# Compressed probabilities in three fp32r parts, one transpose and one matmul a head, and later tiles at other SBUF offsets

## The edit

Instead of GpSimd, VectorE multiplies the compressed probabilities by their shares, right after it has made the shares. It writes three columns groups for each half of the tokens: the high part, the rest, and the high part again. One transpose of 112 columns brings both halves to PSUM (rows 0 to 47 and 64 to 111), ScalarE copies each into its own columns of `prob_ct`, whose other rows stay zero. The compressed values stand in the same 112 rows as high, high and low part, so one fp32r matmul of 112 rows and 256 columns gives the product to the accuracy of the two parts. The values are made in this form once, ahead of the attention (one slot later than before). `hid` is half as large, and `f_lead` and `ya_lead`, 32 bytes a partition each, are gone, so `o_hl`, `f_hl`, `ya_hl` and all tiles behind them start at a multiple of 64 bytes in a partition; before, they started 32 bytes off one.

```diff
+PART, PARTS, HALF_ROWS = 16, 3, 64
+STACK = HALF_ROWS + PARTS * PART
...
-        v_c = sb("v_c", [NC, GROUPS, DH], scope=s1)
-        v_cg = sb("v_cg", [NC, DH], scope=s1)
+        v_c = sb("v_c", [STACK, GROUPS, DH], F32R, scope=s1)
+        v_cg = sb("v_cg", [STACK, DH], F32R, scope=s1)
...
-        hid = sb("hid", [P, 2, 2, GROUPS * NC], scope=s1)
+        hid = sb("hid", [P, 2, GROUPS * NC], scope=s1)
...
-            prob_ct = sb("prob_ct", [NC, S], scope=s1c)
+            prob_hl = sb("prob_hl", [P, P], scope=s1c)
+            prob_ct = sb("prob_ct", [STACK, S], F32R, scope=s1c)
+
+            hid_v = [prob[f][:, 0:GROUPS * STACK] for f in range(2)]
...
-        f_lead = sb("f_lead", [P, 8], scope=s2)
...
-        ya_lead = sb("ya_lead", [P, 8], scope=s3)
...  GpSimd, group():
-                for b, t, lo, w in ((1, 0, O_SEL, P), (1, 1, O_SEL + P, S), (0, 0, O_CMP, NC),
-                                    (0, 1, O_CMP + 16, NC), (2, 0, O_WIN, P), (2, 1, O_WIN + P, S)):
+                for b, t, lo, w in ((1, 0, O_SEL, P), (1, 1, O_SEL + P, S), (2, 0, O_WIN, P), (2, 1, O_WIN + P, S)):
...  ScalarE, take_pt():
             a(prob_t[:, 0, :], m[2][:, 0:TRI], ACT.Copy)
-            a(prob_ct[:, 0:P], m[2][0:NC, TRI:BLK], ACT.Copy)
-            a(prob_t[:, 1, :], m[3][:, 0:TRI], ACT.Copy)
-            a(prob_ct[:, P:S], m[3][0:NC, TRI:BLK], ACT.Copy).then_inc(pt_ready, 1)
+            for t in range(TT):
+                rows_t = slice(t * HALF_ROWS, t * HALF_ROWS + PARTS * PART)
+                a(prob_ct[rows_t, t * P:(t + 1) * P], m[2][rows_t, TRI:BLK], ACT.Copy)
+            a(prob_t[:, 1, :], m[3][:, 0:TRI], ACT.Copy).then_inc(pt_ready, 1)
...  VectorE, compressed():
-            v.tensor_copy(v_c[:, :, :].rearrange("p g d -> p (g d)"), m[1][0:NC, :]).then_inc(kvc_ready, 1)
+            v_all = v_c[:, :, :].rearrange("p g d -> p (g d)")
+            v.memset(prob_hl[:, :], 0.0)
+            own.link(v.tensor_copy(v_all, m[1][0:STACK, :]))
+            for t in range(TT):
+                low = slice(t * HALF_ROWS + 2 * PART, t * HALF_ROWS + 3 * PART)
+                last = tt(v_all[low, :], m[1][low, :], v_all[low, :], ALU.subtract)
+            last.then_inc(kvc_ready, 1)
...  VectorE, make_share(), behind the shares:
+            dve.wait_ge(share_ready, head + 1)
+            if not (isinstance(gi, int) and head == 0):
+                dve.wait_ge(pt_done, head)
+            by_half = "p (t k) -> p t k"
+            pr_c = prob[n % 2][:, O_CMP:O_CMP + 2 * PART].rearrange(by_half, t=TT)[:, :, 0:NC]
+            own_share = share[n % 2][:, 0, :].unsqueeze(2).to_broadcast([P, TT, NC])
+            part = [prob_hl[:, :].rearrange(by_half, t=TT)[:, :, c * PART:c * PART + NC].bitcast(F32R) for c in range(PARTS)]
+            tt(part[0], pr_c, own_share, ALU.mult)
+            tt(part[2], pr_c, own_share, ALU.mult)
+            own.link(tt(pr_c, pr_c, own_share, ALU.mult))
+            tt(part[1], pr_c, part[0].bitcast(F32), ALU.subtract).then_inc(parts_ready, 1)
...  TensorE, transposes():
             pe.wait_ge(probs_ready, gi * HPG + (n + 1))
+            pe.wait_ge(parts_ready, gi * HPG + (n + 1))
...
-            tr(m[2][0:NC, TRI:BLK], pr[:, O_CMP:O_CMP + NC], ident[:, :])
-            tr(m[3][0:NC, TRI:BLK], pr[:, O_CMP + 16:O_CMP + 16 + NC], ident[:, :]).then_inc(pt_done, 1)
+            tr(m[2][0:STACK, TRI:BLK], prob_hl[:, 0:STACK], ident[:, :]).then_inc(pt_done, 1)
```

More of the change, by code:

```diff
@@ L286, in program @@
     scores_done, masked, exps_done = sem("scores_done"), sem("masked"), sem("exps_done")
-    share_ready, probs_ready = sem("share_ready"), sem("probs_ready")
+    share_ready, probs_ready, parts_ready = sem("share_ready"), sem("probs_ready"), sem("parts_ready")
     pt_done, pt_ready, o_done, o_ready = sem("pt_done"), sem("pt_ready"), sem("o_done"), sem("o_ready")
@@ L448, in _ @@
         load_bias(0)
+        g.memset(prob_ct[:, :].bitcast(F32), 0.0)
         group(0, first=True)
@@ L996, in hidden @@
             dve.wait_ge(hid_done, 1)
-            v.tensor_copy(hid[:, :, :, :].rearrange("p n f c -> p (n f c)"),
-                          m[2][:, 0:4 * GROUPS * NC]).then_inc(hid_copied, 1)
+            for f in range(2):
+                cleared = v.memset(hid_v[f], 0.0)
+            own.link(cleared)
+            for f in range(2):
+                o = (2 + f) * GROUPS * NC
+                for t in range(TT):
+                    rows_v = hid_v[f].rearrange("p (g r) -> p g r", g=GROUPS)[:, :, t * HALF_ROWS:t * HALF_ROWS + PARTS * PART]
+                    v.tensor_copy(rows_v.rearrange("p g (c k) -> p g c k", c=PARTS)[:, :, :, 0:NC],
+                                  m[2][:, o:o + GROUPS * NC].rearrange("p (g k) -> p g k", g=GROUPS).unsqueeze(2)
+                                  .to_broadcast([P, GROUPS, PARTS, NC]))
+            v.tensor_copy(hid[:, :, :].rearrange("p f c -> p (f c)"), m[2][:, 0:2 * GROUPS * NC]).then_inc(hid_copied, 1)
         def compressed():
@@ L1069, in _ @@
         q_scale = DH ** -0.5
-        take_block(Pos(C_Q), B_Q, B_Q, NO_CROSS_Q, q_t[:, :, ::-1], MIX, q_scale, extras={3: hidden, 5: compressed})
+        take_block(Pos(C_Q), B_Q, B_Q, NO_CROSS_Q, q_t[:, :, ::-1], MIX, q_scale, extras={3: hidden, 6: compressed})
         take_block(Pos(C_Q + NB), B_Q + 2, B_Q, NO_CROSS_Q, q_t[:, :, ::-1], MIX, q_scale,
                    extras=heads_out(0), urgent=softmaxes(0))
-        with own.loop(1, GROUPS - 1, 4 * HPG + 2) as gi:
+        with own.loop(1, GROUPS - 1, 5 * HPG + 2) as gi:
             take_block(Pos(C_Q + NB, gi, NB), gi * 2 + (B_Q + 2), B_Q, NO_CROSS_Q, q_t[:, :, ::-1], MIX, q_scale,
@@ L1706, in compressed @@
             for f in range(2):
-                mm(m[0][:, 0:GROUPS * NC], w2[:, 0, f, :], hid[:, 0, f, :], start=f == 0, stop=f == 1)
+                mm(m[0][:, 0:GROUPS * NC], w2[:, 0, f, :], hid[:, f, :], start=f == 0, stop=f == 1)
             for gr in range(GROUPS):
                 for f in range(2):
-                    last = mm(m[1][0:NC, gr * DH:(gr + 1) * DH], hid[:, 1, f, gr * NC:(gr + 1) * NC], w2[:, 1, f, :],
+                    last = mm(m[1][0:STACK, gr * DH:(gr + 1) * DH], hid_v[f][:, gr * STACK:(gr + 1) * STACK], w2[:, 1, f, :],
                               start=f == 0, stop=f == 1)
@@ L1769, in attentions @@
             return {s: lambda s=s: attention(gi, s) for s in range(slots)}
-        gemm(Pos(C_Q), B_Q, B_Q, steps={2: hidden, 4: compressed}, first_wait=B_VC + 1)
+        gemm(Pos(C_Q), B_Q, B_Q, steps={2: hidden, 5: compressed}, first_wait=B_VC + 1)
         gemm(Pos(C_Q + NB), B_Q + 2, B_Q, steps=attentions(0))
```

## The program it belongs to

```python
p_c = masked_softmax(s_c, mask_c)                       # [b, g, h, 256 tokens, 15]
o_c = jnp.einsum('bghtc,bcgd->btghd', p_c, vcc)         # vcc: 15 compressed values a group
...
o = gates[..., 0] * o_c + gates[..., 1] * o_s + gates[..., 2] * o_w
return o @ w_out
```

## Where the time went without the edit

| | before |
|---|---|
| median time (3 runs) | 2156.36 us (2156.34 to 2156.58) |
| profiled execution | 2156.56 us, span 2154.9 us |
| TensorE matmul busy | 2144.7 us (100%) |
| TensorE weight load busy | 1875.6 us (87%) |
| VectorE busy | 1402.0 us (65%) |
| ScalarE busy | 1045.4 us (49%) |
| GpSimd busy | 68.8 us (3%) |
| granted TensorE clock | 0.999 |
| chain that ended last | PE 99%; line 1534 51%, line 1542 26%, line 1736 1%, line 1752 under 1% |

### Profiler output for the unedited kernel

One profiled execution on the slowest core, in us unless ns is written; L12 is line 12 of the kernel. 1 busy time (PEld: TensorE's weight loads), 2 busy tenths in 40 slices (PEclk: granted clock), 3 DMA queues, 4 the chain that ended last, 5 costly groups with the idle time before them and its releaser, 6 DMA issues.

```text
span 2154.9 us, 34222 instructions
## 1 busy us (share of the span) xinstructions
PE 2144.7 (100%) x12210; PEld 1875.6 (87%) x12210; DVE 1402.0 (65%) x1840; ACT 1045.4 (49%) x1371; POOL 68.8 (3%) x145
## 2 busy tenths in 40 slices
PE   9999999999999999999999999999999999999998
PEld 8888889888888888888888888888888888888886
DVE  7766655766666666645556777867777676566564
ACT  6565555544444444434445555444454454444443
POOL 1001221000000000000000000000000000000000
PEclk9999999999999999999999999999999999999999
DMA  8585333555656566565555555545555555555554
GB/s 297 186 271 192 120 128 128 185 186 185 195 169 205 181 196 191 173 200 186 186 185 181 166 169 194 185 158 194 186 176 177 169 191 181 191 188 188 184 200 137
DMA packets 109319, 396.60 MB, mean 184 GB/s; under 512 B 12387, under 2 KB 12403, under 8 KB 109105
## 3 DMA queue, kind: packets, MB, share of 16 engines
q1 hardware_dynamic: 106848, 386.97, 55.3%
q0 software_dynamic: 2240, 8.38, 1.2%
q10 hardware_dynamic: 144, 0.03, 0.0%
HBM read 390.87 MB, written 2.13 MB: 182 GB/s over the span
## 4 chain that ended last, share of the span: by engine, by line
PE 99%; DMA 0%; ACT 0%; POOL 0%; POOLq 0%; issue 0%; SPq 0%
PE set L1534 51%; PE set L1542 26%; PE set L1560 4%; PE set L1566 2%; PE set L1506 2%; PE set L1505 2%; PE set L1504 2%; PE set L1490 1%; PE set L1492 1%; PE set L1491 1%; PE misc L1677 1%; PE set L1648 1%; PE misc L1750 1%; PE misc L1736 1%; PE misc L1897 0%; PE misc L1752 0%
## 5 line engine op out<-in xcount | busy, mean ns | idle before, releaser
L807 DVE TENSOR_TENSOR w_hl<-raw,w_hl 128x1024 fp32r<-128x1024 f32 x729 | 886.6, 1225 | 574.3 <-ACT w_hl L485 568.4
L485 ACT ACTIVATE w_hl<-raw 128x1024 fp32r<-128x1024 f32 x729 | 762.2, 1056 | 798.8 <-PE set L1542 354.7
L1534 PE MATMUL set<-x_hl,w_hl 128*128 128x512 f32 x3520 | 857.2, 393 | 0.0
L1534 PEld LDWEIGHTS set<-x_hl,w_hl 128*128 128x128 f32 x3520 | 644.5, 188 | 124.6 <-issue 0.7
L1542 PEld LDWEIGHTS set<-x_hl,w_hl 128*128 128x128 f32 x3520 | 452.9, 191 | 18.6 <-issue 0.9
L1542 PE MATMUL set<-x_hl,w_hl 128*128 128x256 f32 x3520 | 462.9, 283 | 0.0
L1534 PE MATMUL set<-f_hl,w_hl 128*128 128x512 f32 x704 | 172.7, 396 | 0.0
L1534 PEld LDWEIGHTS set<-f_hl,w_hl 128*128 128x128 f32 x704 | 129.3, 188 | 28.1
L492 ACT ACTIVATE cross<-set 128x512 f32<-128x512 f32 (+1 forms) x142 | 83.2, 586 | 124.2 <-PE set L1534 112.0
L1542 PEld LDWEIGHTS set<-f_hl,w_hl 128*128 128x128 f32 x704 | 90.1, 188 | 4.3
L1560 PE MATMUL set<-w_hl,x_hl 128*128 128x512 f32 x384 | 92.9, 391 | 0.0
(11 more groups left out here) (318 smaller groups left out, 1792.0 us busy)
## 6 DMA issues: line engine op xcount, KB each, us to landing
raw<-in_weights SPq DMA_DIRECT2D x730, 512.0 KB, 4.1
bias_g<-bias POOLq DMA_DIRECT2D x4, 572.0 KB, 3.9
cur<-in_cur POOLq DMA_DIRECT2D x4, 535.0 KB, 3.6
h<-in_x SPq DMA_DIRECT2D x4, 512.0 KB, 7.4
bias<-u_dram POOLq DMA_DIRECT2D x1, 2048.0 KB, 15.0
out<-y_t SPq DMA_DIRECT2D x8, 256.0 KB, 2.4
post_row<-in_post POOLq DMA_DIRECT2D x1, 1024.0 KB, 6.5
w<-in_w POOLq DMA_DIRECT2D x1, 256.0 KB, 4.8
```

Source lines behind the costliest of these rows:

```text
L485: a(high, whole, ACT.Copy).then_inc(hi_ready, 1)
L807: tt(low, whole, high.bitcast(F32), ALU.subtract).then_inc(lo_ready, 1)
L1534: last = mm(out[:, f * 2 * S:(f + 1) * 2 * S], w[:, 0, c], hl[:, kt, :, :], start=first and k == 0, stop=low_first, skip_group_check=True)
```

## Timing with the edit

Run time stayed within half a per cent, down by 0.3%.

| | before | after |
|---|---|---|
| median time (9 runs each) | 2156.4 us | 2150.17 us (2148.74 to 2150.6) |
| ratio, 95% interval | | 0.997 [0.9962, 0.9978] |
| span of the profiled execution | 2154.9 us | 2148.5 us |
| TensorE matmul busy | 2144.7 us | 2132.1 us |
| VectorE busy | 1402.0 us | 1413.5 us |

The account below looks back on a forecast made before the run. TensorE was taken to set the time nearly everywhere (99% of the chain of waits). The terms summed as 2156.4 - 9.8 - 7.6 + 1.3, about 2140 us, with a range of 2134 to 2149 us.

Parts of the forecast that it names:

- What leaves TensorE's stream: Compressed matmul in fp32r saves 0.50 us, one small transpose less 0.11 us: 0.61 us a head, 9.8 us over 16 heads.
- the stall of 0.14 us: Six transposes behind the compressed matmul take 0.80 us where 0.66 is expected; counted as staying, though possibly due to the narrow matmul.
- Where VectorE's work lands: Four operations before masking add 0.6 to 0.7 us against 0.5 us slack, in two heads of each group: about 1 us.
- The size of the four operations: VectorE's four small operations a head in front of the masking, priced at about 0.13 us each, plus one wait.
- The one-off preparation: Preparing the compressed values once costs some 0.5 us more at most.
- The offsets: The 32-byte offset explains 3.75 against 3.65 us per sixteen 512-column matmuls; over 1216 such matmuls 7.6 us goes.

## Looking back

### Why the prediction was wrong

The forecast was 2140 us, 2134 to 2149; the kernel took 2150.17 us where it had taken 2156.4. The direction was right, and TensorE's saving was there and larger than forecast. The main cause of the small gain is that VectorE's new work was put on the path to TensorE: four small operations stand between the shares of one head (gate over sum) and the masking of the next, and in 14 of 16 heads TensorE now waits for the masked scores before it starts the values, the products of probabilities and values. With nothing changed but those four operations moved behind the masking, the kernel took 2142.08 us, 8.1 us less. The trace accounts for the same amount: 3.6 + 1.0 = 4.6 us of idle time ahead of the values, and 14 first steps behind a wait that are about 0.25 us longer (0.67 to 0.70 us instead of 0.43), 3.5 us. In the middle of the attention a head takes 9.92 us before the change, 9.69 after it (237.83 to 247.52 us) and 9.18 with the operations moved. After the change it is no longer TensorE's own work that sets this time, but a loop of waits: from TensorE's transposes through ScalarE's copies and exponentials, VectorE's shares, its four operations and the masking back to TensorE's values. Between 200 and 262 us ScalarE's exponentials alone have 14.2% of the chain that ended last.

Step by step:

- **What leaves TensorE's stream: right in kind, too small.** The forecast had 0.61 us a head from the matmul of the compressed probabilities and one transpose less, with the stall of 0.14 us in the transposes behind the matmul counted as staying. It went too: 0.80 to 0.66 us, so 0.75 us a head, about 12 us instead of 9.8. With the 15-row fp32 matmul filled up to 112 rows with zeros, and nothing else changed, the kernel took 2151.05 us, 5.4 us less than before: 0.19 us of the matmul's 0.62 and the 0.14 us behind it belong to its few rows. The Trainium skill, TensorEngine Tiling (Array Packing), section Key Properties, says that a change of the tiling mode drains TensorE, and section Available Configurations lists modes of 32, 64 and 128 rows. The traces agree as far as the 0.33 us a head, for which the weight loads behind the 15-row matmul stood still and which vanish when this matmul has 112 rows; which mode a matmul of 15 rows is given is not shown by them. The trace of the kernel before had the sign: a fp32 matmul of the same columns with full rows took 0.43 us there.
- **Where VectorE's work lands: the step that failed.** The forecast had about 1 us in all for VectorE's four operations in front of the masking, from an addition of 0.6 to 0.7 us against a slack of 0.5 us, in two heads of each group. Two things were wrong. The values wait for the masked scores in nearly every head, not in two of four: the wait is coded for heads 0 and 1 of a group, but the loop over a group's slots runs the values of heads -2 to 1, the last two heads of the group before among them, so the condition holds throughout the loop, and only the last two heads of all do not wait. And the four operations held up the masking for 1.04 us. What they cost was 8.1 us, the time that came back when they were moved.
- **The size of the four operations.** They were priced at about 0.13 us each. The row of `ntop`, the last operation of the masking, which the forecast had in front of it, said otherwise: 0.64 us for 128x6 elements. In front of the masking they run at the same time as GpSimd's multiplications, and two of them take 0.39 and 0.49 us; behind the masking, when GpSimd is through, they take 0.18 to 0.19 us each and 0.52 us together. Moving them thus helped twice. That GpSimd's work is what lengthens them is argued from these times; no run changed it alone.
- **The one-off preparation** was priced at half a microsecond, without a row. No wait of TensorE stands at that place after the change. A wait that the forecast did not have is for GpSimd, once: at the last head TensorE waits 1.5 us for its four multiplications, which take 4.05 us there and 1.95 or 1.96 us in every other head. The wait stays when VectorE's four operations are moved, and with nothing but the offsets changed in the kernel before it is 1.0 us. Why these multiplications take longer there stays open.
- **The offsets: right in direction, less than half in size.** Sixteen 512-column matmuls took 3.65 us with the tile x_hl moving and 3.75 us with f_hl, which started 32 bytes off a multiple of 64. The forecast put the whole difference down to the 32 bytes, 7.6 us. The offsets alone, in the kernel before, gave 2153.18 us, 3.3 us less; the batch went only to 3.72 or 3.73 us, about 2 us over all such batches as an estimate. About as much came from a term that the forecast did not have, 256-column matmuls that move o_hl (1.82 instead of 1.90 us for sixteen), and two new waits of TensorE took 1.5 us back. That the total came to nearly half of the forecast is thus in part luck. With x_hl moved by 32 bytes instead, the kernel took 2163.61 us, 7.1 us more, where the forecast's price would make it about 22 us. In that run f_hl, still 32 bytes off, also went to 3.73 us, so for f_hl the 64 bytes are not shown to be the reason. A comparison of two tiles that differ in several ways was taken as a measurement of one of them. Why batches of f_hl at a multiple of 64 bytes still take longer than those of x_hl stays open.

The terms as measured: -12 us of TensorE's work, +8.1 and +1.5 us of waits, -3.3 us from the offsets, together -5.7 us where -6.2 were timed. Since 1.0 us of wait for GpSimd also stands in the -3.3, the sum is good to about 1 us. With the four operations moved the kernel was 14.4 us faster than before. That this comes close to the forecast of 16 is luck in part, since the larger saving of TensorE and the smaller one from the offsets nearly cancel.

### What to carry to other kernels

When work is moved off the engine that sets the time, follow the loop it lands in: here transposes, ScalarE's copies and exponentials, shares, masking, values, transposes again. Count over the heads how often a conditional wait really holds, and put the new operations behind whatever the bounding engine waits for next; the same four operations cost 8.1 us in one place and none that can be seen in the other. A matmul of few rows that takes longer than one of the same columns with full rows is worth a try with zero rows before its arithmetic is rewritten: here they alone gave 5.4 us, and the whole change 6.2. Of a difference between two tiles only what remains when one property alone is changed may be counted.

### What the runs showed of the hardware that was not expected

- A fp32 matmul of 15 rows and 256 columns took 0.62 us and made the six transposes behind it 0.14 us longer; with 112 rows, 97 of them zero, 0.43 us and no excess: 5.4 us over 16 heads.
- Some of VectorE's smallest operations stretch when they meet GpSimd's. In the changed kernel `ntop`, the last operation of the masking, 128x6 elements, takes 0.17 us, with GpSimd's multiplications (244.70 to 246.66 us) already over. In the kernel before it began at 256.86 us and lasted 0.64, until 257.50, and GpSimd's six multiplications ended at that time:

```profile
255.22 2.25 POOL L442 TENSOR_TENSOR prob<-prob,share 128x128 f32<-128x128 f32 x6 [7.65 <-DVE share L1043]
```

  GpSimd ends at 257.47 us. In each of nine heads in a row (207 to 288 us) of the kernel before, `ntop` ends 0.02 or 0.03 us behind GpSimd, whether it lasted 0.37 us or 0.64. With the parts moved behind the masking, GpSimd is at work from 242.40 to 244.30 us, and `ntop` lasts 0.38 us, from 243.95 to 244.33. The Trainium skill, SBUF — State Buffer, section SBUF: two separate sides, says that GpSimd and VectorE's operations in a two-port mode, or with two SBUF inputs, share a pair of SBUF ports that one instruction takes for its whole length while the other engine blocks. The ends of `ntop` agree with it to 0.03 us; no run here changed GpSimd's work alone, or shows the mode of `ntop`.
- The time of fp32r matmuls depends on where the moving operand starts, and not in one direction. With x_hl moved to a start 32 bytes off a multiple of 64, sixteen of 512 columns took 3.73 us instead of 3.65, and sixteen of 256 columns 1.87 instead of 1.91. With o_hl it was the other way for 256 columns: 1.90 us for sixteen at 32 bytes off, also after a move of 64 bytes, and 1.82 at a multiple of 64. With f_hl, 512 columns went from 3.75 to 3.73 us by a move of 64 bytes that left it 32 bytes off. What in the address decides is open.
